# Mixture-of-experts stage: gate-up weights in four parts, and a fourth expert fixed ahead of the sorting

## The chip, the core and the metric

The program runs on one core of one Trainium2 chip. The metric is device time in microseconds (us) for one execution; lower is better. The core has five engines that run their own instruction streams and meet at semaphores: PE (matrix multiplies), DVE (vector work), ACT (activations and copies), POOL (index work, and the indirect transfers), and SP (which here only issues transfers). Sixteen DMA engines move all data between the chip's memory (HBM) and the on-chip memory; each issuing engine has a queue on them, SP's is q1, POOL's is q0, ACT's is q10.

## What is computed

Two layers of a decoder: an attention and state-space mixer, then a mixture of experts; a convolution module, then a second mixture of experts. All data is float32, there are 1024 tokens of 1024 channels. The change is in the mixture of experts, which runs once in each layer. Its reference, cut to what matters:

```python
def hierarchical_moe(h, w_group, b_group, w_expert, b_expert, w_gate_up, w_down):
    xt = h.reshape(n_tok, dm)
    g_logits = xt @ w_group + b_group                     # 4 groups
    g_sel = argmax(g_logits)
    e_logits = (xt @ w_expert + b_expert) of the group g_sel   # 8 experts in a group
    top_v, top_i = top_k(e_logits, 2)
    gate = softmax(g_logits)[g_sel] * softmax(top_v)
    eid = g_sel * 8 + top_i                               # 32 experts, 2048 (token, expert) slots
    ...                                                   # slots sorted by expert
    def expert_block(xb, e):
        gu = xb @ w_gate_up[e]                            # 1024 x 1024
        return (silu(gu[:, :512]) * gu[:, 512:]) @ w_down[e]   # 512 x 1024
    y[token] += gate * out
```

Every expert is used in both layers, so each layer reads 32 gate-up matrices of 4 MB (4.19 million bytes) and 32 down matrices of 2 MB.

## The kernel before

**Places.** `moe(k, layer)` works through 32 places, one expert each. The first `FIXED` = 3 places hold experts 0, 1 and 2 in both layers. The other 29 experts are sorted on the chip by how many tokens chose them, and the sorted rank decides the place (`place_of`), so a list of experts, `order`, has to be read before anything of place 3 can be fetched. A place has room for a fixed number of blocks of 32 tokens (`CAP`, from `capacities`): by place 3, 3, 3, 3, 2, 3, 2, 3, 2, 4, 2, 4, then 2 and 3 in turn, and 3, 3, 3, 2, 2 at the end (its last 3-block run begins at place 27), 84 blocks in all. Tokens beyond the room would go through a separate loop (`over`); with these inputs it has no turn, and with the rooms of the changed kernel none either: counted from the reference, expert 3 has 76 tokens in the first layer and 119 in the second, and the fifteenth largest of the other 28 has 60 in both.

**Work of one place on PE.** `gate_up(n)` (L1459 on) makes one block: 8 row slices `j` of the weights times 4 column groups `g`, 32 matmuls, accumulated in one PSUM bank (`GU + n % 2`). All blocks of the place follow one another; then `turn_expert` transposes the tokens of the next place; then `down(n)` (L1474 on) multiplies each block with the down weights, 16 matmuls a block. Between the two, ACT makes the SiLU (L1294), DVE multiplies and transposes (`hidden`, L1636 and L1640); behind them ACT copies the result (L1288) and POOL scatters its rows to HBM (L1356). POOL also gathers the tokens of the place four ahead (L1349).

**Buffers.** Gate-up weights have four buffers (`gu_of`), three of their own and the residual stream's (`x`), which is parked in HBM during the stage; the last four places use only three of them. Down weights have three buffers; the third holds the tables of the sorting until `over_ready`, which DVE gives at the end of `index_overflow`, behind the first `hidden`.

**SP's queue.** SP issues the loads in one fixed order, and each wait holds what stands behind it. Ahead of `order_ready` it loads the weights of places 1 and 2 (place 0 was loaded during the stage before). Then, for place q from 3 to 15: gate-up of q when the last block that uses its buffer is through (`gu_done`), then down of q - 1 when place q - 4 has finished its downs (`d_done`); from 16 on the down load stands first. At the end come the return of the parked residual stream, in layer 0 the first loads of the convolution module, and in layer 1 the loads of the scattered rows and the output.

A whole gate-up matrix is one transfer, one semaphore, and one run of 32 KB for each of the 128 partitions, since partition p holds rows 8p to 8p + 7:

```python
w_gu = I["moe_w_gate_up"][layer].rearrange("e (p k) n -> e p k n", p=P)
def load_gate_up(sp, e, p):
    sp.dma_start(wgu[p], w_gu[at(e)].rearrange("a p k n -> p (a k) n")).then_inc(gu_loaded[p], 16)
```

Of the kernel before, what the change touches and what calls it, by code (L numbers as in the profile page):

```python
# [21 lines left out]
P = 128  # L22
D = 1024
T = 1024
NT = T // P
KD = D // P
# [23 lines left out]
FIXED, FULL, LARGE = 3, 2, 13  # L50
# [3 lines left out]
TURNS, LAST_FULL = 12, 17  # L54
# [15 lines left out]
def capacities():  # L70

    n = NE - FIXED
    by_place = [3 * TB] * FIXED + [0] * n
# [960 lines left out]
def moe(k, layer):  # L1034
# [13 lines left out]
    with ExitStack() as ctx:  # L1048
# [109 lines left out]
        gu_loaded = [k.dma_sems[layer]["gu_loaded0"]] + [sem(f"gu_loaded{p}_") for p in range(1, 4)]  # L1158
# [19 lines left out]
        TRN, GU, Y = 0, 2, 6  # L1178
# [19 lines left out]
        def _(sp):  # L1198
# [9 lines left out]
            sp.wait_ge(x_parked, 16 * (SQUARED_EARLY + 1))  # L1208
            sp.wait_ge(order_ready, 1)
            down = 2  # L1210
            for q in range(FIXED, BOUND):
                e = sp.value_load(order[0:1, q:q + 1], min_val=0, max_val=NE - 1)
                if q > FIXED:
                    sp.wait_ge(gu_done, last_of[gu_user[q]] + 1)
                load_gate_up(sp, e, gu_of[q])
                if q == FIXED:
                    sp.wait_ge(over_ready, 1)
                else:
                    sp.wait_ge(d_done, last_of[q - 4] + 1)
                load_down(sp, down, (q - 1) % 3)  # L1220
                down = e
            for q in range(BOUND, NE):
# [3 lines left out]
                sp.wait_ge(gu_done, last_of[gu_user[q]] + 1)  # L1226
                load_gate_up(sp, down, gu_of[q])
# [38 lines left out]
        def _(act):  # L1266
# [17 lines left out]
            def y_evacuate(n):  # L1284
# [3 lines left out]
                act.activation(y[:, n % YB, :], ps[:, Y + n % 2, 0:D // 4], ACT.Copy).then_inc(y_ready, 1)  # L1288

            for n in range(NB):  # L1290
# [3 lines left out]
                act.activation(sg[:, n % 2, :], ps[:, GU + n % 2, 0:P], ACT.Silu).then_inc(silu_ready, 1)  # L1294
# [110 lines left out]
        def _(pe):  # L1405
# [53 lines left out]
            def gate_up(n):  # L1459
                q, tl = blocks_of[n]  # L1460
                if tl == 0:
                    pe.wait_ge(xT_ready, 2 * q + 2)
                    pe.wait_ge(gu_loaded[gu_of[q]], 16 * gu_turn[q])
                if n >= 2:
                    pe.wait_ge(hh_ready, n - 1)
                for j in range(KD):
                    for g in range(4):
                        mm = pe.matmul(ps[TB * g:TB * g + TB, GU + n % 2, 0:2 * P].rearrange("p (a f) -> p a f", a=2),  # L1468
                                       xT[:, q % 2, j, TB * tl:TB * tl + TB],
# [840 lines left out]
```

## Time and profile before

| | us |
|---|---|
| median of 3 runs | 2039.64 (2038.15 to 2040.13) |
| span of the profiled execution | 2039.7 |
| experts of layer 0, first gate-up to last down | 546.1 to 1038.1 |
| experts of layer 1, first gate-up to last down | 1504.0 to 1998.6 |
| end of the experts of layer 1 to the end of the span | 41.1 |

The span runs from the first to the last instruction of that one execution and agrees with the median to 0.1 us. Times in all rows are us from the span's start unless they are marked ns. Busy shares say how long an engine worked, not whether anything waited for it; the DMA share is that of 16 DMA engines, and it reads 1.00 to 1.03 when they are all at work all the time, since a packet's time can overlap the next one's.

### The profile page before, as it was taken

Reading aid. Unit: us, or ns where it says so; the run is one execution under the profiler, and the core shown is the slowest. Engines: PE = TensorE matmul, PEld = TensorE weight load, DVE = VectorE, ACT = ScalarE, POOL = GpSimd, SP = SyncE. Lnnn points to the kernel's source line nnn. Section 1 sums busy time; section 2 is a strip of 40 time slices with the busy share of each in tenths; the row PEclk is TensorE's granted clock in tenths of the full one; section 3 lists DMA queues with packets and bytes.
Section 4 is the critical chain, followed back from the end, with each engine's and each line's share of the span. In section 5 each row is a group of like instructions: output and inputs, shape, how many; then the busy total and the mean of one; then the engine's idle time right before and its main releaser. Section 6 shows DMA issues by size and latency. Waiting matters only on the chain. (4 is left out here: it accounts for less than half of the span.)

```text
span 2039.7 us, 46987 instructions
## 1 busy us (share of the span) xinstructions
PE 1861.9 (91%) x20566; PEld 1141.8 (56%) x20566; DVE 883.6 (43%) x1980; ACT 427.2 (21%) x965; POOL 405.6 (20%) x524
## 2 busy tenths in 40 slices
PE   7999999999699999988959999799869999999891
PEld 5677766665466666555645444345546666655551
DVE  3666666564811211111135999893271121121114
ACT  2433332345011111110123122233401111111010
POOL 2211111012122222222122011120112222212120
PEclk9999999999699999999979999899979999999996
DMA  9300000044699999999987446413589999999997
GB/s 324 81 11 1 11 10 10 0 186 168 267 426 426 427 424 427 425 425 427 421 310 195 92 103 134 108 32 134 206 332 422 425 425 426 424 426 428 425 405 276
DMA packets 94256, 541.95 MB, mean 266 GB/s; under 512 B 23366, under 2 KB 46970, under 8 KB 76392
## 3 DMA queue, kind: packets, MB, share of 16 engines
q1 hardware_dynamic: 68376, 479.13, 57.3%
q0 software_dynamic: 23040, 51.43, 9.1%
q10 hardware_dynamic: 2640, 8.44, 1.0%
q8 instruction: 160, 2.62, 0.5%
q14 instruction: 40, 0.33, 0.1%
HBM read 504.29 MB, written 43.03 MB: 268 GB/s over the span
## 5 line engine op out<-in xcount | busy, mean ns | idle before, releaser
L1636 DVE TENSOR_TENSOR acts<-acts,ps 128x128 f32<-128x128 f32 x168 | 66.1, 393 | 781.3 <-ACT acts L1294 780.9
L1356 POOL DMA_INDIRECT y_rows<-rows_in_out,yidx x168 | 166.7, 992 | 747.3 <-ACT rows_in_out L1288 720.5
L1468 PE MATMUL ps<-wgu,xT 128*32 128x256 f32 x5376 | 297.7, 381 | 9.8 <-issue 9.7
L1468 PEld LDWEIGHTS ps<-wgu,xT 128*32 128x32 f32 x5376 | 181.7, 110 | 120.9 <-issue 13.1
L1483 PE MATMUL ps<-wd,acts 128*32 128x256 f32 x3520 | 198.6, 380 | 0.0
L1468 PE MATMUL ps<-x_res,xT 128*32 128x256 f32 x2816 | 159.2, 387 | 16.6 <-issue 16.6
L1294 ACT ACTIVATE acts<-ps 128x128 f32<-128x128 f32 x168 | 46.6, 277 | 608.0 <-PE ps L1468 608.0
L1468 PE MATMUL ps<-early_gu,xT 128*32 128x256 f32 x2560 | 146.7, 389 | 7.9 <-DVE xT L1629 4.1
L1483 PEld LDWEIGHTS ps<-wd,acts 128*32 128x32 f32 x3520 | 110.9, 110 | 74.8 <-issue 6.7
L1468 PEld LDWEIGHTS ps<-x_res,xT 128*32 128x32 f32 x2816 | 96.3, 112 | 77.6 <-issue 22.5
L2232 DVE SCALAR_TENSOR_TENSOR conv<-dd,par,conv 128x256 f32<-128x256 f32 (+1 forms) x255 | 131.4, 589 | 0.2
L1288 ACT ACTIVATE rows_in_out<-ps 128x256 f32<-128x256 f32 x168 | 64.4, 384 | 304.5 <-PE ps L1483 304.5
L1468 PEld LDWEIGHTS ps<-early_gu,xT 128*32 128x32 f32 x2560 | 85.0, 113 | 66.9 <-issue 10.1
L865 PEld LDWEIGHTS ps<-m_hT,early_gu 128*128 128x128 f32 x1024 | 116.1, 192 | 4.7 <-issue 3.3
L865 PE MATMUL ps<-m_hT,early_gu 128*128 128x128 f32 x1024 | 116.9, 275 | 0.7 <-DMA early_gu<-in_w_in 0.7
L1859 PE MATMUL ps<-c_hT,early_wd 128*128 128x512 f32 x256 | 114.4, 600 | 3.4 <-ACT sig L2020 3.2
L1895 PE MATMUL ps<-w_pw,c_hT 128*128 128x512 f32 x256 | 114.4, 602 | 1.5 <-ACT c_hT L2037 1.5
L1867 PE MATMUL ps<-c_hT,early_wd 128*128 128x512 f32 x256 | 112.5, 592 | 0.0
L1483 PE MATMUL ps<-early_wd,acts 128*32 128x256 f32 x1856 | 104.7, 380 | 0.0
L919 PE MATMUL ps<-w_out_sb,m_yT 128*128 128x512 f32 x192 | 86.3, 602 | 0.0
L1859 PEld LDWEIGHTS ps<-c_hT,early_wd 128*128 128x128 f32 x256 | 49.0, 192 | 65.4 <-issue 65.0
L1867 PEld LDWEIGHTS ps<-c_hT,early_wd 128*128 128x128 f32 x256 | 48.7, 190 | 61.2 <-issue 61.2
(354 smaller groups left out, 2225.1 us busy)
## 6 DMA issues: line engine op xcount, KB each, us to landing
wgu<-in_moe_w_gate_up SPq DMA_DIRECT2D x32, 4096.0 KB, 30.8
wd<-in_moe_w_down SPq DMA_DIRECT2D x42, 2048.0 KB, 30.4
early_gu<-in_moe_w_gate_up SPq DMA_DIRECT2D x18, 4096.0 KB, 30.7
x_res<-in_moe_w_gate_up SPq DMA_DIRECT2D x14, 4096.0 KB, 28.8
early_wd<-in_moe_w_down SPq DMA_DIRECT2D x22, 2048.0 KB, 26.4
early_wd<-in_conv_w_pw SPq DMA_DIRECT2D x22, 512.0 KB, 5.5
conv<-prod POOLq DMA_DIRECT2D x20, 512.0 KB, 4.5
x_res<-x_park SPq DMA_DIRECT2D x2, 4096.0 KB, 45.9
```

The costliest lines, as they stand in the source:

```text
L865: mm = pe.matmul(ps[:, bank, (t % 4) * P:(t % 4 + 1) * P], w_x[:, j, t * P:(t + 1) * P], hT[:, j, :], start=(j == 0), stop=(j == KD - 1))
L919: mm = pe.matmul(ps[:, bank, :], attn_T[p][:, j, :] if j < 4 else yT[:, j, :], w_out[:, j, 512 * half:512 * half + 512], start=(j == 0), s ...
L1288: act.activation(y[:, n % YB, :], ps[:, Y + n % 2, 0:D // 4], ACT.Copy).then_inc(y_ready, 1)
L1294: act.activation(sg[:, n % 2, :], ps[:, GU + n % 2, 0:P], ACT.Silu).then_inc(silu_ready, 1)
L1356: pool.indirect_dma_start(out=y_quarters, out_offset=bass.IndirectOffsetOnAxis(ap=yidx[:, tl, q:q + 1], axis=0), in_=y[:, n % YB, :], in_o ...
L1468: mm = pe.matmul(ps[TB * g:TB * g + TB, GU + n % 2, 0:2 * P].rearrange("p (a f) -> p a f", a=2), xT[:, q % 2, j, TB * tl:TB * tl + TB], wg ...
L1483: mm = pe.matmul(ps[TB * g:TB * g + TB, Y + n % 2, 0:D // 4], hhT[:, n % 4, TB * j:TB * j + TB], wd[q % 3][:, j, D // 4 * g:D // 4 * g + D ...
L1636: tt(hh[:, n % 2, :].rearrange("q (k f) -> q k f", k=KF), by_k(sg[:, n % 2, :]), by_k(ps[:, GU + n % 2, P:2 * P]), ALU.mult).then_inc(hh_r ...
L1859: mm = pe.matmul(ps[:, GATE, :], wg[:, p, j, :], hT[:, j, HALF * h:HALF * h + HALF], start=(j == 0), stop=(j == KD - 1))
L1867: mm = pe.matmul(ps[:, LIN + n % 2, :], wa[:, p, j, :], hT[:, j, HALF * h:HALF * h + HALF], start=(j == 0), stop=(j == KD - 1))
L1895: mm = pe.matmul(ps[:, BACK + half, :], yT[:, j, :], w_pw2[:, j, 512 * half:512 * half + 512], start=(j == 0), stop=(j == CT - 1))
L2232: ins = dve.scalar_tensor_tensor(out=out[s], in0=dd[:, s, q + k0:q + k1], scalar=par[:, c, 2 * q - 1 + s:2 * q + s], in1=out[s] if r else ...
```

## The change

Gate-up weights are fetched as four transfers of two row slices each, with a semaphore for each part. PE runs part by part, all blocks of the place in each part, so that up to four blocks are open at a time, in four PSUM banks (`GU + n % 4`). After each part it counts `gu_part_done`, and SP may refill that part of the buffer. Expert 3 becomes a fixed place with room for four blocks; its gate-up load moves ahead of the wait for `order_ready`, and the down load of place 2 moves behind the gate-up load of place 4. The sorted experts are 28, the room is 85 blocks. On DVE `index_overflow` moves from behind the first `hidden` to ahead of it.

```diff
-FIXED, FULL, LARGE = 3, 2, 13
+FIXED_CAP = (3 * TB, 3 * TB, 3 * TB, 4 * TB)
+FIXED, FULL, LARGE = len(FIXED_CAP), 2, 12
+PARTS = 4
-TURNS, LAST_FULL = 12, 17
+TURNS, LAST_FULL = 12, 16
...
-        def load_gate_up(sp, e, p):
-            sp.dma_start(wgu[p], w_gu[at(e)].rearrange("a p k n -> p (a k) n")).then_inc(gu_loaded[p], 16)
+        part = [slice(KD // PARTS * r, KD // PARTS * (r + 1)) for r in range(PARTS)]
+
+        def load_gate_up_part(sp, e, p, r):
+            sp.dma_start(wgu[p][:, part[r], :], w_gu[at(e)][:, :, part[r], :].rearrange("a p k n -> p (a k) n")).then_inc(gu_loaded[p][r], 16)
+
+        def load_gate_up(sp, e, q):
+            user = gu_user[q]
+            for r in range(PARTS):
+                if user is not None:
+                    if r < PARTS - 1:
+                        sp.wait_ge(gu_part_done, (PARTS - 1) * user + r + 1)
+                    else:
+                        sp.wait_ge(gu_done, last_of[user] + 1)
+                load_gate_up_part(sp, e, gu_of[q], r)
...
             sp.wait_ge(x_parked, 16 * (SQUARED_EARLY + 1))
+            load_gate_up(sp, 3, 3)
             sp.wait_ge(order_ready, 1)
-            down = 2
+            down = FIXED - 1
             for q in range(FIXED, BOUND):
                 e = sp.value_load(order[0:1, q:q + 1], min_val=0, max_val=NE - 1)
-                if q > FIXED:
-                    sp.wait_ge(gu_done, last_of[gu_user[q]] + 1)
-                load_gate_up(sp, e, gu_of[q])
+                load_gate_up(sp, e, q)
                 if q == FIXED:
                     sp.wait_ge(over_ready, 1)
-                else:
-                    sp.wait_ge(d_done, last_of[q - 4] + 1)
+                    load_down(sp, 2, 2)
+                sp.wait_ge(d_done, last_of[q - 4] + 1)
                 load_down(sp, down, (q - 1) % 3)
...
-            def gate_up(n):
-                q, tl = blocks_of[n]
-                if tl == 0:
-                    pe.wait_ge(xT_ready, 2 * q + 2)
-                    pe.wait_ge(gu_loaded[gu_of[q]], 16 * gu_turn[q])
-                if n >= 2:
-                    pe.wait_ge(hh_ready, n - 1)
-                for j in range(KD):
+            def gate_up(q):
+                blocks = range(first_of[q], last_of[q] + 1)
+                pe.wait_ge(xT_ready, 2 * q + 2)
+                if q == 0:
+                    pe.wait_ge(first_gu_loaded, 16)
+                for r in range(PARTS):
+                    if q:
+                        pe.wait_ge(gu_loaded[gu_of[q]][r], 16 * (gu_turn[q] - (gu_of[q] == 0)))
+                    for n in blocks:
+                        tl = blocks_of[n][1]
+                        if r == 0:
+                            if n >= 4:
+                                pe.wait_ge(hh_ready, n - 3)
+                        for j in range(KD // PARTS * r, KD // PARTS * (r + 1)):
...
+                        if r == PARTS - 1:
+                            mm.then_inc(gu_done, 1)
+                    if r < PARTS - 1:
+                        mm.then_inc(gu_part_done, 1)
...
             place_overflow()
+            index_overflow()
             for n in range(NB):
                 q, tl = blocks_of[n]
                 hidden(n)
...
-                if n == 0:
-                    index_overflow()
```

On SP, at the head of the experts of layer 0, before (`wd` and `early_wd` are buffers of down weights; `wgu`, `early_gu` and `x_res` are the gate-up buffers; `TENSOR_LOAD order` reads the next sorted expert, `ISA` rows carry waits):

```order
L1185 DMA wd<-in_moe_w_down 128x4096
L1182 DMA wgu<-in_moe_w_gate_up 128x8192 x2
L1212 TENSOR_LOAD order
L1212 ISA x2
L1182 ISA
L1182 DMA x_res<-in_moe_w_gate_up 128x8192
L1185 DMA wd<-in_moe_w_down 128x4096
L1212 TENSOR_LOAD order
L1212 ISA x2
L1182 ISA
L1182 DMA early_gu<-in_moe_w_gate_up 128x8192
```

And the same place in the changed kernel:

```order
L1201 DMA wd<-in_moe_w_down 128x4096
L1188 DMA wgu<-in_moe_w_gate_up 128x2048 x8
L1188 DMA x_res<-in_moe_w_gate_up 128x2048 x4
L1229 TENSOR_LOAD order
L1229 ISA x2
L1188 ISA
L1188 DMA early_gu<-in_moe_w_gate_up 128x2048
L1188 ISA
L1188 DMA early_gu<-in_moe_w_gate_up 128x2048
```

The load into `x_res` has passed the first reading of `order`; a transfer writes 2048 elements (8 KB) into a partition where it wrote 8192 (32 KB); and the parts of the load into `early_gu` each have a wait of their own.

On PE, the gate-up of the second place and what surrounds it, before (names behind "waits" are those of the semaphores' numbers and can be another stage's: `s_masked` stands for `hh_ready`, `row_ready` for the load):

```order
L1468 MATMUL ps<-wgu,xT 32x256 [waits s_masked,row_ready,dve_link]
L1468 MATMUL ps<-wgu,xT 32x256 x31
L1468 MATMUL ps<-wgu,xT 32x256 [waits s_masked]
L1468 MATMUL ps<-wgu,xT 32x256 x31
L1468 MATMUL ps<-wgu,xT 32x256 [waits s_masked]
L1468 MATMUL ps<-wgu,xT 32x256 x31
```

And in the changed kernel (`waited`, `pool_link`, `act_link` and `dve_link` stand for the four parts of the load, `dt_ready` for `hh_ready`):

```order
L1488 MATMUL ps<-wgu,xT 32x256 [waits waited,dec_ready]
L1488 MATMUL ps<-wgu,xT 32x256 x7
L1488 MATMUL ps<-wgu,xT 32x256 [waits dt_ready]
L1488 MATMUL ps<-wgu,xT 32x256 x7
L1488 MATMUL ps<-wgu,xT 32x256 [waits dt_ready]
L1488 MATMUL ps<-wgu,xT 32x256 x7
L1488 MATMUL ps<-wgu,xT 32x256 [waits pool_link]
L1488 MATMUL ps<-wgu,xT 32x256 x23
L1488 MATMUL ps<-wgu,xT 32x256 [waits act_link]
L1488 MATMUL ps<-wgu,xT 32x256 x23
L1488 MATMUL ps<-wgu,xT 32x256 [waits dve_link]
L1488 MATMUL ps<-wgu,xT 32x256 x23
```

The same 96 matmuls stand in four runs of 24, three blocks of 8 in each, and every run waits for its own part of the weights.

## Rows read from the trace of the kernel before

**Rows 1.** Layer 0 in stretches: length, each engine's busy us, granted clock, DMA share, GB/s

```profile
528.00:546.00 18.00, 7.20 (x53) 5.46 (x52) 16.87 (x42) 0.51 (x1) 4.83 (x4) 0.50 0.18 50
546.00:558.00 12.00, 11.87 (x192) 6.22 (x192) 10.76 (x34) 0.56 (x2) 0.00 (x0) 0.87 0.93 375
558.00:862.00 304.00, 304.00 (x5356) 184.40 (x5352) 57.59 (x156) 36.13 (x109) 75.25 (x75) 1.00 1.01 425
862.00:1027.50 165.50, 150.31 (x2584) 92.64 (x2577) 26.72 (x72) 17.55 (x53) 34.98 (x36) 0.98 1.00 422
```

**Rows 2.** Layer 1, the stretch ahead of the experts, the same columns

```profile
1492.50:1504.00 11.50, 4.67 (x20) 4.21 (x20) 10.78 (x35) 0.00 (x0) 4.93 (x4) 0.50 0.28 82
```

**Rows 3.** PE in order of time, layer 0: start, length, instruction, idle before

```profile
546.13 12.06 PE L1468 MATMUL ps<-early_gu,xT 128*32 128x256 f32 x192 [1.96 <-DVE xT L1629]
...
564.36 10.54 PE L1468 MATMUL ps<-wgu,xT 128*32 128x256 f32 x192
...
581.05 10.54 PE L1468 MATMUL ps<-wgu,xT 128*32 128x256 f32 x192
...
682.41 14.00 PE L1468 MATMUL ps<-wgu,xT 128*32 128x256 f32 x256
...
704.29 7.09 PE L1468 MATMUL ps<-wgu,xT 128*32 128x256 f32 x128
...
1027.53 7.11 PE L1468 MATMUL ps<-early_gu,xT 128*32 128x256 f32 x128 [1.41 <-issue]
1034.43 3.66 PE L1483 MATMUL ps<-wd,acts 128*32 128x256 f32 x64
```

**Rows 4.** PE's waits, in layer 0 and then in layer 1: total, times, longest

```profile
PE ps L1468 <- issue: 15.2, 5, 5.4
...
PE ps L1468 <- issue: 15.0, 5, 3.9
```

**Rows 5.** Loads of the last place, issue to landing: 991.76, 998.10; 1949.43, 1955.77

```profile
early_gu<-in_moe_w_gate_up SPq DMA_DIRECT2D x1, 4096.0 KB, 35.7
...
wd<-in_moe_w_down SPq DMA_DIRECT2D x1, 2048.0 KB, 34.9
...
early_gu<-in_moe_w_gate_up SPq DMA_DIRECT2D x1, 4096.0 KB, 37.0
...
wd<-in_moe_w_down SPq DMA_DIRECT2D x1, 2048.0 KB, 36.1
```

**Rows 6.** DMA queues: packets, MB, share; windows 592.3:1027.5, 504:522 (two rows), 2016:2030

```profile
q1 hardware_dynamic: 7807, 169.51, 91.0%
...
q1 hardware_dynamic: 255, 6.75, 88.0%
q10 hardware_dynamic: 144, 1.05, 13.9%
...
q1 hardware_dynamic: 1589, 5.79, 102.5%
```

**Rows 7.** PE in layer 1: first transposes and last gate-up

```profile
1499.96 1.95 PE L1450 MATMUL ps<-ident,rows_in_out 128*128 128x128 f32 x8
...
1986.48 8.65 PE L1468 MATMUL ps<-early_gu,xT 128*32 128x256 f32 x128 [2.46 <-issue]
```

**Rows 8.** Gathers of layer 1, issue to landing: the first (1495.12) and the fifth (1522.19)

```profile
rows_in_out<-h_rows,hidx POOLq DMA_INDIRECT x1, 4.3
...
rows_in_out<-h_rows,hidx POOLq DMA_INDIRECT x1, 15.3
```

**Rows 9.** SP's queue in order of time, head and tail of layer 0

```profile
557.10 0.33 SPq L1185 DMA_DIRECT2D wd<-in_moe_w_down  x1
...
1000.44 33.20 SPq L1737 DMA_DIRECT2D c_rows<-in_conv_norm_g  x2
```

**Rows 10.** One transfer of 1 MB in 8 KB runs, alone: issue to landing

```profile
x_park<-x_res SPq DMA_DIRECT2D x1, 1024.0 KB, 4.5
```

More of the change, by code:

```diff
@@ L72, in capacities @@
     n = NE - FIXED
-    by_place = [3 * TB] * FIXED + [0] * n
+    by_place = list(FIXED_CAP) + [0] * n
     for nth in range(n):
@@ L1157, in moe @@
         dve_link, pool_link = sem("m_dve_link"), sem("m_pool_link")
-        gu_loaded = [k.dma_sems[layer]["gu_loaded0"]] + [sem(f"gu_loaded{p}_") for p in range(1, 4)]
+        first_gu_loaded = k.dma_sems[layer]["gu_loaded0"]
+        gu_loaded = [[sem(f"gu_loaded{p}_{r}_") for r in range(PARTS)] for p in range(4)]
+        gu_part_done = sem("gu_part_done")
         x_parked, x_back = k.dma_sems[layer]["x_parked"], k.dma_sems[layer]["x_back"]
@@ L1225, in _ @@
                 down = sp.value_load(order[0:1, q:q + 1], min_val=0, max_val=NE - 1)
-                sp.wait_ge(gu_done, last_of[gu_user[q]] + 1)
-                load_gate_up(sp, down, gu_of[q])
+                load_gate_up(sp, down, q)
             sp.wait_ge(d_done, last_of[NE - 4] + 1)
@@ L1287, in y_evacuate @@
                     act.wait_ge(stored[n % YB], 16 * (n // YB))
-                act.activation(y[:, n % YB, :], ps[:, Y + n % 2, 0:D // 4], ACT.Copy).then_inc(y_ready, 1)
+                act.activation(y[:, n % YB, :], ps[:, Y + n % YBANKS, 0:D // 4], ACT.Copy).then_inc(y_ready, 1)
             for n in range(NB):
@@ L1293, in _ @@
                     act.wait_ge(hh_ready, n - 1)
-                act.activation(sg[:, n % 2, :], ps[:, GU + n % 2, 0:P], ACT.Silu).then_inc(silu_ready, 1)
+                act.activation(sg[:, n % 2, :], ps[:, GU + n % 4, 0:P], ACT.Silu).then_inc(silu_ready, 1)
                 q = blocks_of[n][0]
@@ L1457, in turn_expert @@
                 turn_tokens(q % XB, turned)
[L1459 to L1472 removed]
+            def gate_up(q):
[12 more added lines that the diff above has]
+                        for j in range(KD // PARTS * r, KD // PARTS * (r + 1)):
+                            for g in range(4):
+                                mm = pe.matmul(ps[TB * g:TB * g + TB, GU + n % 4, 0:2 * P].rearrange("p (a f) -> p a f", a=2),
+                                               xT[:, q % 2, j, TB * tl:TB * tl + TB],
+                                               wgu[gu_of[q]][:, j, :].rearrange("p (a f) -> p a f", a=2)[:, :, P * g:P * g + P],
+                                               start=(j == 0), stop=(j == KD - 1))
+                        if r == PARTS - 1:
+                            mm.then_inc(gu_done, 1)
+                    if r < PARTS - 1:
+                        mm.then_inc(gu_part_done, 1)
             def down(n):
@@ L1478, in down @@
                     pe.wait_ge(wd_loaded[q % 3], 16 * (q // 3 + 1))
[L1479 to L1480 removed]
+                if n >= YBANKS:
+                    pe.wait_ge(y_ready, n - YBANKS + 1)
                 for j in range(KF):
                     for g in range(4):
[L1483 removed]
+                        mm = pe.matmul(ps[TB * g:TB * g + TB, Y + n % YBANKS, 0:D // 4], hhT[:, n % 4, TB * j:TB * j + TB],
                                        wd[q % 3][:, j, D // 4 * g:D // 4 * g + D // 4], start=(j == 0), stop=(j == KF - 1))
@@ L1488, in _ @@
             for q in range(NE):
-                for n in range(first_of[q], last_of[q] + 1):
-                    gate_up(n)
+                gate_up(q)
                 if q + 1 < NE:
@@ L1657, in count_overflow @@
                 cap = cap_e[:, FIXED:NE]
-                dve.memset(cap_e[:, 0:FIXED], float(CAP[0])).then_inc(dve_link, 1)
-                link.n += 1
+                for e in range(FIXED):
+                    dve.memset(cap_e[:, e:e + 1], float(CAP[e])).then_inc(dve_link, 1)
+                link.n += FIXED
                 link(ts(cap, nth[:], float(FULL + LARGE), float(TB), ALU.is_lt, ALU.mult))
```

10 lines of the change are left out of this document (2 added, 8 removed).

## The prediction

> **What bounds the kernel now.** I read the slices of the span first: DMA and PE both stand near full in the two expert stages, so the question is which of them sets the end there. The table by stretches answers it. From 558 on the DMA engines are at work all the time, 425 GB/s at a share of 1.01, and in the last third, when PE has begun to wait, nothing changes for them: 422 GB/s at 1.00 [rows 1]. PE meanwhile works without a gap for 304 us and then waits five times, 15.2 us in all, for what the trace calls "issue"; those are the loads, since the last of them ends at 1027.53, when the gate-up load issued at 991.76 has landed (991.76 + 35.7 = 1027.5) [rows 1, 3 to 5]. So PE starts with a stock of fetched experts, eats it up, and at the end runs at the pace of the loads. Per place PE needs 16.7 us for three blocks (564.36 to 581.05) and 21.9 us for four (682.41 to 704.29) [rows 3]; by the same rows two blocks take about 11.5 us, so on the mean PE is the faster of the two. **The end of a stage is therefore the landing of the last weights plus a short tail.** What is worth anything is: fewer bytes after the start, fewer idle DMA moments, a dearer or cheaper byte, and the tail. The one place where DMA has time to spare is ahead of the stage: 18 us at a share of 0.18 in layer 0, 11.5 us at 0.28 in layer 1 [rows 1, 2], while SP waits for the order of the experts.
>
> **The change, part by part**, each as a shift of the landing of the last weights, per layer.
>
> *Expert 3's gate-up load moves into that spare time.* The weights' queue moved 169.51 MB in 91.0% of 435.2 us [rows 6], 428 GB/s, so a 4.19 MB matrix is worth 9.8 us: **-9.8**. The spare time holds it in layer 0; in layer 1 it fills the stretch nearly to its end, and I come back to that.
>
> *What DMA then lacks at the start.* With four gate-up buffers full and the down buffers taken, DMA has nothing to fetch until PE releases the first part of place 0. The first gate-up takes 12.06 us where the second takes 10.54; the extra 1.5 us is the start at the lower clock (0.50 ahead of it, 0.87 over the first stretch) [rows 1, 3] and falls into the first part: 10.54 / 4 + 1.5 = 4.2 us of idle DMA. Before, the same stretch lost 7% of 12 us, 0.8 us. **+3.4** (2.6 to 4.2). From there parts come free every 2.6 us, and one takes about 2.5 us to fetch.
>
> *Expert 3's fourth block* costs PE 5.2 us, at a time when DMA waits for buffers and not the other way round; what is queued (a down load, and parts already released) covers about half. **+2.3** (0 to 5.2). Later the 85th block would cost nothing, because PE has slack.
>
> *Smaller runs.* A matrix is now moved in 512 runs of 8 KB instead of 128 of 32 KB. What a run costs beyond its bytes can be read off: in one window ACT's 8 KB runs took 0.139 x 18 us x 16 engines / 128 = 312.8 ns each, while the weights beside them (runs of 16 and 32 KB, 24 on the mean) took 307.6 ns for 8 KB; the 4 KB runs near the end of the span took 162.4 ns against 153.1 ns for 4 KB of weights [rows 6]. Taken as a fixed price per run, the first says 5.2 / (1 - 8/24) = 7.8 ns, the second 9.3 / (1 - 4/24) = 11.2 ns. An engine gets 24 more runs for each matrix: 0.19 or 0.27 us. I take 0.19, since that row has the size in question; 28 loads cost 5.3 us, of which some 0.6 fall into idle moments: **+4.7** (0, if a full queue hides the price, to 7.0).
>
> First what the trace says of cutting transfers: 512 KB transfers in a backed-up queue run at a share of 1.025, so their fixed times overlap, and I cost the cut itself at nothing [rows 6]. The Trainium skill says otherwise for a transfer by itself ("DMA: Bandwidth & Descriptors", Bandwidth): batch to 1 MiB or more, with 341 GB/s measured at 1 MB against 425 at 16 MB. By its table 28 matrices would take some 68 us more per layer, an estimate; that is the fourth rival.
>
> *Sum for the landing of the last weights:* -9.8 + 3.4 + 2.3 + 4.7 = **+0.6** per layer.
>
> *Release by parts* gives less than it seems. From place 16 on SP first waits for the downs of place q - 4, and by then all parts of that place's gate-up are long released; before, the queue is already full. I cost it at nothing beyond the start above. SP issues some 96 more transfers per layer at 0.33 us [rows 9], 32 us spread over 480, while it spends most of that time waiting. What stands behind the new waits is the down load of place 2, issued about 558.6 instead of 557.10 [rows 9], needed by PE after 591; nobody waits for it.
>
> *Blocks that finish together.* All blocks of a place now end within the last quarter of its gate-up, so SiLU, product and transpose of the first block run under the last blocks and the transposes that follow; no cost, except in the last place, which has no transposes and where the wait for the down weights hides it. `index_overflow` now stands ahead of the first block's product, under a first gate-up that hands that block over only in its last quarter; DVE is busy 10.76 of the 12 us of that stretch with the same work in another order [rows 1], so I cost it at nothing, and at up to 1.2 us, the DVE time left there, if the order does not fit.
>
> *The tail.* PE can now work on a last matrix while it lands, but the down weights of that place land 5.5 us after it (998.10 + 34.9 = 1033.0, and 1955.77 + 36.1 = 1991.9) [rows 5], so the end becomes that landing plus two downs, 3.7 us [rows 3]. Layer 1: 1998.6 becomes 1995.5 before any shift, or 1997.1 if the slow clock seen in the last gate-up (8.65 us against 7.11) hits the downs [rows 3, 7]: **-2.3** (-3.1 to -1.5). In layer 0 I count nothing: SP hangs in one issue until 1033.64 [rows 9], half a us after the last down weights, and the convolution stage starts behind what SP issues then, so its start moves with that landing.
>
> *The gathers of layer 1.* Expert 3's load now fills the stretch from 1492.5, in which the first gather is issued at 1495.12. It landed after 4.3 us, at 1499.4, 0.5 us ahead of the transposes that need it [rows 7, 8]. Beside a full queue a gather takes 15.3 us, 11 longer, with runs of 24 KB between its own; with 8 KB a third of that, 3.7, less the slack: 0 to 3.2. I take half: **+1.7**. In layer 0 the load is through before the gathers start.
>
> **Total:** +0.6 in layer 0; +0.6 + 1.7 - 2.3 = 0.0 in layer 1; the profiled execution's 2039.7 us becomes 2040.3. That execution lies 0.1 us from the median, so the prediction is 2040.3. About 0.2%, 4.1 us, is what a measurement of this kernel can tell from no change.
>
> **Rivals.** *First, the runs cost nothing:* in a full queue the price of an 8 KB run hides behind the next one. For it speaks that shares above 1.00 mean overlap; against it that the 4 KB windows deliver fewer GB/s than the weights. Then 2 x 4.7 us go: 2030.9. *Second, DMA stops being the bound:* the early load and the parts give PE so much stock that its waits vanish. 15.2 + 15.0 us of waits and 1.6 of slow clock go [rows 3, 4, 7], two blocks of 5.2 come: about 2018. Against it: DMA has had no idle moment since 558, so bytes would have to get cheaper. *Third, slower: the runs cost what the 4 KB rows say*, 11.2 ns, in the 28 loads of each layer that DMA fetches while PE waits for it: +2.3 per layer, 2044.9. It passes the bound of "slower" where a run costs over 10.3 ns. For it: it is the steadier window, over 1400 runs; against it: those runs are half the size and go partly to HBM. *Fourth, each part pays its fixed time:* a 1 MB transfer alone took 4.5 us [rows 10] where its bytes take 2.5; 84 more at 2 us would give some 170 us per layer, about 2380. Against it the 512 KB transfers above.
>
> **How the numbers follow.** Forecast 0.45 (within 0.2%: 0.38, below 0.04, above 0.03); first rival 0.26; second 0.06; third 0.20; fourth 0.03. Faster 0.04 + 0.26 + 0.06 = 0.36; same 0.38; slower 0.03 + 0.20 + 0.03 = 0.26. The range reaches to the first rival at 2030.9 and a us below, and above to the third at 2044.9 plus the upper ends of the fourth block or the gather (some 3 us): 2030 to 2048. The forecast's own range is 2034 to 2045.
>
> **What would show it.** In the changed kernel's trace: a DMA share still at 1.00 from about 618 on; the weights' queue at a lower rate, some 420 GB/s instead of 428 in its share of time; an idle DMA stretch of about 4 us right after the first gate-up starts; PE's waits moved from the gate-up to the downs (L1506), of about the same sum; the first gate-up of layer 1 later by 1 to 2 us. I am wrong if the last gate-up weights of layer 0 land before 1024 or after 1032, or if PE's waits are gone.

## Result and profile after

The changed kernel takes **2049.06 us** (median of 4 runs, 2047.34 to 2049.97) against 2039.61 us (2038.15 to 2040.13) of the kernel before on the same chip: a ratio of 1.005 with a 95% interval of 1.0036 to 1.0064. It is slower by 9.45 us; forecast was +0.6, and the upper end of the range was 2048.

The profiled execution is the fastest of the four, 2047.34 us with a span of 2045.6. In all runs that list both, the time is the span plus 1.7 to 1.9 us. So the profiled execution of the kernel before, with its span of 2039.7, was one of about 2041.5, somewhat above its median (the section on its profile put span and median side by side as if they were one measure; the predicted *change* does not depend on that). The two traces differ by 5.9 us in all; the rest of the 9.45 is where the two profiled executions lie among their runs. What the traces are good for is the place of the loss, and the sizes come from the timed runs.

Layer 0 of the changed kernel in the stretches of [rows 1], the same columns, with the end of the stage added:

```profile
528.00:546.00 18.00, 7.57 (x60) 5.84 (x64) 16.85 (x50) 0.00 (x0) 4.82 (x4) 0.50 0.70 268
546.00:558.00 12.00, 12.00 (x184) 6.25 (x180) 9.39 (x26) 0.51 (x2) 0.00 (x0) 0.80 0.60 212
558.00:862.00 304.00, 304.00 (x5372) 184.29 (x5368) 56.97 (x154) 35.80 (x109) 75.58 (x75) 1.00 1.00 411
862.00:1027.50 165.50, 157.09 (x2700) 101.90 (x2696) 28.84 (x78) 18.49 (x56) 35.53 (x36) 0.98 1.02 421
1027.50:1040.00 12.50, 9.38 (x152) 5.88 (x148) 1.38 (x4) 0.92 (x3) 0.53 (x1) 0.86 0.72 304
```

The early load is there: the first stretch moves 268 GB/s where it moved 50, and the second, in which DMA waits for the first released part, only 212 where it moved 375. Then the long stretch delivers 411 GB/s instead of 425 at a share of 1.00: 304 us at 14 GB/s less is 4.3 MB, 10 us of DMA work, as much as the early load had won. Two stretches of 12 us inside it are not full:

```profile
612.00:624.00 12.00, 12.00 (x216) 7.51 (x216) 2.01 (x6) 1.81 (x5) 5.00 (x5) 1.00 0.83 302
756.00:768.00 12.00, 12.00 (x219) 7.26 (x208) 1.27 (x4) 1.70 (x5) 4.66 (x5) 1.00 0.91 359
```

SP's weights, in the window of the first of [rows 6]: 165.40 MB in 91.0% of 435.2 us, 418 GB/s in their share of time, before 428.

```profile
q1 hardware_dynamic: 18761, 165.40, 91.0%
```

PE in order of time, layer 0, to be read beside [rows 3]:

```profile
545.21 13.34 PE L1488 MATMUL ps<-early_gu,xT 128*32 128x256 f32 x192 [1.95 <-DVE xT L1651]
...
1026.12 7.11 PE L1488 MATMUL ps<-early_gu,xT 128*32 128x256 f32 x128
1036.36 4.94 PE L1506 MATMUL ps<-wd,acts 128*32 128x256 f32 x64 [3.12 <-issue]
```

The last gate-up starts 1.4 us earlier than before and has its weights, but the last downs start 1.9 us later and wait for theirs: the last down weights, issued at 996.41, land 39.9 us later at 1036.3, where they landed at 1033.0 [rows 5]. That landing is what the prediction added up, and it moved by 3.3 us, not 0.6. From first gate-up to last downs the stage has become 2.9 us longer. PE's waits in layer 0 have all moved to the downs, and they are fewer, 11.5 us in place of the 15.2 of [rows 4]:

```profile
PE ps L1506 <- issue: 10.1, 4, 3.1
PE ps L1506 <- DVE acts L1662: 1.4, 2, 1.1
```

The first part of place 4 is issued 5.6 us after the first gate-up starts; SP's queue, layer 0:

```profile
550.78 8.34 SPq L1188 DMA_DIRECT2D early_gu<-in_moe_w_gate_up  x4
```

In layer 1 the first gate-up starts 5.85 us later than before (1509.86 instead of 1504.01), 3.2 of it brought along to the router (which starts at 1464.65 instead of 1461.47). The rest is the first gather, issued at 1498.24, which now takes 8.5 us instead of 4.3 [rows 8], and for which the transposes wait; its landing, and PE behind it:

```profile
rows_in_out<-h_rows,hidx POOLq DMA_INDIRECT x1, 8.5
```

```profile
1506.78 1.97 PE L1464 MATMUL ps<-ident,rows_in_out 128*128 128x128 f32 x8 [3.52 <-DMA rows_in_out<-h_rows,hidx]
...
1509.86 12.31 PE L1488 MATMUL ps<-early_gu,xT 128*32 128x256 f32 x192 [1.11 <-DVE xT L1651]
...
1999.90 3.66 PE L1506 MATMUL ps<-wd,acts 128*32 128x256 f32 x64 [3.15 <-issue]
```

### The profile page after: what moved, and what is told of

Same layout as the page of the kernel before. It is cut to its first block and busy times, and to the rows that moved or that the text cites. A ratio compares the mean times of both kernels' runs of the same rounds, so it can differ in the third digit from the quotient of the medians.

```text
span 2045.6 us, 47898 instructions
## 1 busy us (share of the span) xinstructions
PE 1869.3 (91%) x20758; PEld 1150.6 (56%) x20758; DVE 885.1 (43%) x1990; ACT 428.7 (21%) x969; POOL 407.3 (20%) x526
## 5 line engine op out<-in xcount | busy, mean ns | idle before, releaser
L1506 PE MATMUL ps<-wd,acts 128*32 128x256 f32 x3520 | 203.2, 386 | 15.1 <-issue 13.0
L1488 PE MATMUL ps<-early_gu,xT 128*32 128x256 f32 x3456 | 194.5, 386 | 3.1 <-DVE xT L1651 3.1
L1506 PEld LDWEIGHTS ps<-wd,acts 128*32 128x32 f32 x3520 | 115.6, 112 | 90.5 <-issue 24.1
L1488 PEld LDWEIGHTS ps<-early_gu,xT 128*32 128x32 f32 x3456 | 116.3, 112 | 78.0 <-issue 4.8
L1506 PE MATMUL ps<-early_wd,acts 128*32 128x256 f32 x1920 | 111.5, 389 | 8.0 <-issue 7.1
L1488 PE MATMUL ps<-x_res,xT 128*32 128x256 f32 x2048 | 113.1, 379 | 0.0
L1488 PEld LDWEIGHTS ps<-x_res,xT 128*32 128x32 f32 x2048 | 66.7, 110 | 43.8 <-DMA x_res<-in_moe_w_gate_up 0.2
L1506 PEld LDWEIGHTS ps<-early_wd,acts 128*32 128x32 f32 x1920 | 63.1, 112 | 49.8 <-issue 13.6
L1881 PEld LDWEIGHTS ps<-c_hT,early_wd 128*128 128x128 f32 x256 | 48.4, 190 | 64.7 <-issue 64.3
```

The lines of the kernel that those rows point to most:

```text
L1488: mm = pe.matmul(ps[TB * g:TB * g + TB, GU + n % 4, 0:2 * P].rearrange("p (a f) -> p a f", a=2), xT[:, q % 2, j, TB * tl:TB * tl + TB], wg ...
L1506: mm = pe.matmul(ps[TB * g:TB * g + TB, Y + n % YBANKS, 0:D // 4], hhT[:, n % 4, TB * j:TB * j + TB], wd[q % 3][:, j, D // 4 * g:D // 4 * ...
L1881: mm = pe.matmul(ps[:, GATE, :], wg[:, p, j, :], hT[:, j, HALF * h:HALF * h + HALF], start=(j == 0), stop=(j == KD - 1))
```

## Experiments

Twelve kernels ran, each beside the kernel before on the same chip (its medians there: 2039.57 to 2039.99). Differences between the medians of two of these kernels are uncertain by one to three us, by the spread of their runs. Where the text gives a stage's length, it is the time from the start of the first gate-up to the start of the last downs, in kernels in which these wait for the last down weights.

### 1. The size of the runs alone

The kernel before, each load in four transfers of two row slices, back to back; release and waits as before:

```diff
-            sp.dma_start(wgu[p], w_gu[at(e)].rearrange("a p k n -> p (a k) n")).then_inc(gu_loaded[p], 16)
+            for r in range(4):
+                sp.dma_start(wgu[p][:, 2 * r:2 * r + 2, :], w_gu[at(e)][:, :, 2 * r:2 * r + 2, :].rearrange("a p k n -> p (a k) n")).then_inc(gu_loaded[p], 16)
...
-                    pe.wait_ge(gu_loaded[gu_of[q]], 16 * gu_turn[q])
+                    pe.wait_ge(gu_loaded[gu_of[q]], 64 * gu_turn[q] - 48 * (gu_of[q] == 0))
```

> The kernel before, with each gate-up load issued as four transfers of 8 KB runs back to back and nothing else changed (same release, same waits, PE waits for all four). Theory A, the bytes became dearer: 28 loads a layer that DMA fetches without a pause, at 0.19 to 0.27 us each, twice: +10.6 to +15.1 us, 2050 to 2055, and the weights' queue near 418 GB/s in its share of time instead of 428. Theory B, the new order of loads costs the time (DMA without work at the start, the fourth block) and the runs next to nothing: at most +3, below 2043, the queue still near 428.

Measured: 2051.27 us, ratio 1.006 (1.0047 to 1.0073), **+11.7** (9.6 to 14.9 by the interval). Theory A. Then the same with two transfers of four slices, 16 KB runs (`range(2)` and `4 * r:4 * r + 4` above, 32 and 16 in the wait):

> The kernel before with each gate-up load issued as two transfers of 16 KB runs, nothing else changed. A fixed price per run (8 more runs an engine and matrix where the 8 KB kernel has 24 more): a third of its +11.7, +3.9, 2043.5. If the price appears only at 8 KB: no change, 2039 to 2040.5; if it is as large as at 8 KB: 2051.

Measured: 2043.43 us, ratio 1.0016 (1.0007 to 1.0025), **+3.8** (1.4 to 5.1): a third, as a fixed price per run has it. SP's queue over 660 to 960, all of it deep in the saturated part: packets, MB, share. The kernel before:

```profile
q1 hardware_dynamic: 5390, 116.84, 91.0%
```

With 16 KB runs:

```profile
q1 hardware_dynamic: 7992, 116.36, 91.3%
```

With 8 KB runs:

```profile
q1 hardware_dynamic: 13097, 115.10, 91.5%
```

That is 428, 425 and 419 GB/s in the queue's share of 300 us. A run has two prices here. *In the whole kernel's time:* 11.7 us over 29 loads in two layers is 0.20 us a matrix, over 24 more runs an engine 8.4 ns (6.9 to 10.7 by the interval); 3.8 us the same way, over 8 more runs, 8.2 ns. *In the queue's own time* it is dearer: at 428 GB/s the 115.10 MB would have taken 268.9 us of the queue's 300, and they took 274.5, 5.6 us more for some 487 more packets an engine, 11 to 12 ns each. The packets of the three traces over this stretch say the same: 1219 ns on the mean for 32 KB, 616 for 16 KB and 314 for 8 KB, so that each run more costs 12 ns. By that the 8 KB kernel should have lost 16.7 us and the 16 KB kernel 5.6. The shares of all queues together rise at the same time, 100.9, 101.0 and 101.3%, so packets overlap more: 0.4% of some 470 us in each of two layers is 3.8 us, an estimate, and most of the difference for 8 KB. Both rows of the prediction are near: its 7.8 ns to what arrives in the kernel's time, its 11.2 ns to what a packet takes.

### 2. The number of transfers alone

The same kernel, cut by partitions, so that the runs keep their 32 KB:

```diff
-                sp.dma_start(wgu[p][:, 2 * r:2 * r + 2, :], w_gu[at(e)][:, :, 2 * r:2 * r + 2, :].rearrange("a p k n -> p (a k) n")).then_inc(gu_loaded[p], 16)
+                sp.dma_start(wgu[p][32 * r:32 * r + 32, :, :], w_gu[at(e)][:, 32 * r:32 * r + 32, :, :].rearrange("a p k n -> p (a k) n")).then_inc(gu_loaded[p], 16)
```

> The kernel before, with each gate-up load issued as four transfers of 32 partitions each, so that a transfer has 1 MB but its runs keep their 32 KB. It tells the number of transfers from the size of the runs. Theory A (size of the runs): no change, 2039 to 2041. Theory C (each transfer has a price of its own, of 0.05 us or more, or 32 partitions spread worse over the DMA engines): 84 more transfers a layer at 0.05 us, +8 us, 2048 or more.

Measured: a ratio of 1.4514 (1.4437 to 1.459); the profiled execution took 2976.78 us. It tells nothing of the number of transfers, because transfers to 32 partitions are slow, for a reason that no run here shows: the four of experiment 1 are as many, and ran at 419 GB/s. The stretch 660 to 960 in the kernel before:

```profile
660.00:960.00 300.00, 289.21 (x5048) 176.97 (x5040) 53.28 (x142) 34.12 (x103) 71.94 (x72) 0.99 1.01 426
```

And with loads of 32 partitions:

```profile
660.00:960.00 300.00, 154.03 (x2255) 93.63 (x2247) 22.92 (x60) 15.30 (x46) 33.13 (x33) 0.77 1.01 195
```

The DMA engines are busy all the time in both, but move 195 GB/s instead of 426. The Trainium skill ("DMA: Bandwidth & Descriptors", Rules for kernel authors) says to use 128 partitions and 1 MiB or more for a transfer; here 1 MiB was kept and the partitions were not. By time alone runs and transfers are not told apart: experiment 1's prices go with 8 and 24 more runs, but 1 and 3 more transfers stand in the same ratio (0.20 us a matrix is also 67 ns a transfer). That the price lies with the runs rests on its packets, whose own time grew with each cut.

### 3. Each half of the change alone

The four parts with three fixed experts and the loads in the order of before, against the changed kernel:

```diff
-FIXED_CAP = (3 * TB, 3 * TB, 3 * TB, 4 * TB)
-FIXED, FULL, LARGE = len(FIXED_CAP), 2, 12
+FIXED_CAP = (3 * TB, 3 * TB, 3 * TB)
+FIXED, FULL, LARGE = len(FIXED_CAP), 2, 13
-TURNS, LAST_FULL = 12, 16
+TURNS, LAST_FULL = 12, 17
-            load_gate_up(sp, 3, 3)
-                    load_down(sp, 2, 2)
-                sp.wait_ge(d_done, last_of[q - 4] + 1)
+                else:
+                    sp.wait_ge(d_done, last_of[q - 4] + 1)
```

> The four parts alone: fetch, use and release in four parts as in the changed kernel, but three experts fixed and the capacities and the order of loads of the kernel before. Theory A: the runs' +10.6 to +15.1, less the tail of layer 1 (1.5 to 3.1): +7.5 to +13.6, 2047 to 2053. Theory B: the tail alone, -1.5 to -3.1, some 2037.

Measured: 2049.72 us, ratio 1.0054 (1.0041 to 1.0067), +10.2. Theory A. This kernel has the changed kernel's four PSUM banks and its order of `index_overflow` too; it is no slower than the kernel with the 8 KB runs alone, so no cost of either shows. The fourth expert with whole loads, again against the changed kernel:

```diff
-PARTS = 4
+PARTS = 1
```

> The fourth fixed expert alone: the changed kernel with one part, so loads of 32 KB runs, used and released whole, block by block. Both theories: its load goes ahead of the stage (-9.8), but DMA then has nothing to fetch until the whole of place 0 is released, 12 us after the stage starts (+11.2 against the 0.8 that were lost before), and the fourth block adds 0 to 5.2: +1.4 to +6.6 a layer, and layer 1's first gather runs beside a load of 32 KB runs, +3.5 to +11: 2046 to 2064. If the end were set by PE and not by the landing of the last weights, the start would not matter: 2030 to 2040.

Measured: 2049.46 us, ratio 1.0057 (1.0044 to 1.007), +9.9. Both halves lose 10 us, and together they lose 9.45. So the fourth expert with its early load brings almost nothing when it joins the parts (-0.7, not told from zero), where the prediction had -6.5 for it. The second kernel's trace shows the two troubles that its expectation named: DMA waits for the whole of place 0,

```profile
540.00:552.00 12.00, 9.56 (x90) 6.48 (x94) 11.21 (x35) 0.10 (x1) 2.86 (x3) 0.59 0.34 97
```

and layer 1's first transposes wait 5.82 us for the first gather.

### 4. The gather

Of expert 3's early load one part goes ahead, three behind the first gather:

```diff
-            load_gate_up(sp, 3, 3)
+            load_gate_up(sp, 3, 3, 0, 1)
+            sp.wait_ge(gathered[0], 16)
+            load_gate_up(sp, 3, 3, 1)
```

> The changed kernel, but of expert 3's early load only the first part is issued ahead of the stage; its other three parts wait until the first gather has landed. Theory A (layer 1's stage starts late because the first gather runs beside this load, and the delay is kept to the end): the gather lands after 4 to 5 us again instead of 8.5, layer 1's first gate-up starts 3.5 us earlier against its router, the whole -3.5 us, 2045.6. Theory B (the end of the stage is the landing of the last weights, and the late start is taken in by PE's slack): no change, 2049. A third way: the held parts push the next loads back, +2 to +5.

Measured: 2046.48 us, ratio 1.0032 (1.002 to 1.0044), 2.6 less than the changed kernel. Theory A. The gather, and PE in layer 1, which no longer waits for it:

```profile
rows_in_out<-h_rows,hidx POOLq DMA_INDIRECT x1, 4.8
```

```profile
1506.72 1.97 PE L1466 MATMUL ps<-ident,rows_in_out 128*128 128x128 f32 x8
1510.76 13.05 PE L1490 MATMUL ps<-early_gu,xT 128*32 128x256 f32 x192 [2.07 <-DVE xT L1653]
```

These times can't be set beside the changed kernel's as they stand: this execution is the slowest of its six, and its router started at 1469.17. Counted from PE's work just ahead of the transposes (1505.00 here, 1501.37 in the changed kernel), the first gate-up comes 5.8 us later here and 8.5 there, 2.7 us saved, as much as the whole.

### 5. The fourth block, taken away and doubled

Three blocks for expert 3:

```diff
-FIXED_CAP = (3 * TB, 3 * TB, 3 * TB, 4 * TB)
+FIXED_CAP = (3 * TB, 3 * TB, 3 * TB, 3 * TB)
```

> The changed kernel with three blocks for expert 3 instead of four. In layer 1 expert 3 has more tokens than three blocks hold, so the overflow loop works there and the whole is longer by some tens of us; only layer 0, where three blocks hold them, is compared. Theory A (PE is the slower one over the first places, so the fourth block's 5.2 us come back as idle DMA): the idle stretches of the DMA engines at 612 to 648 and at 756 to 768 go, and the last down weights of layer 0 land 4 to 5.8 us earlier than in the changed kernel, at 1030.5 to 1032.3 instead of 1036.3. Theory B (the idle stretches come from the new order of loads, the down load of place 2 behind the parts of place 4): both stay, landing at 1035 to 1037.

The whole took 2121 us, one execution, with the overflow loop behind layer 1's stage. The last down weights of layer 0 landed by 1032.7, 3.7 us earlier: theory B is out, and A is missed by a little. The first stretch that idled is now full, and the second nearly:

```profile
612.00:624.00 12.00, 12.00 (x230) 7.19 (x226) 0.49 (x2) 1.05 (x3) 3.75 (x4) 1.00 1.02 419
756.00:768.00 12.00, 12.00 (x216) 7.30 (x212) 2.36 (x6) 1.33 (x4) 2.65 (x4) 1.00 0.99 408
```

First gate-up and last downs of layer 0, then the same of layer 1:

```profile
545.95 12.06 PE L1488 MATMUL ps<-early_gu,xT 128*32 128x256 f32 x192 [1.95 <-DVE xT L1651]
...
1032.67 5.35 PE L1506 MATMUL ps<-wd,acts 128*32 128x256 f32 x64 [2.99 <-issue]
...
1506.25 13.18 PE L1488 MATMUL ps<-early_gu,xT 128*32 128x256 f32 x192 [1.11 <-DVE xT L1651]
...
1993.06 5.22 PE L1506 MATMUL ps<-wd,acts 128*32 128x256 f32 x64 [3.00 <-issue]
```

The stages are 486.7 and 486.8 us long, against 491.2 and 490.0 in the changed kernel: the block is worth 4.4 and 3.2 us. (The first gate-up runs partly at the lower clock, for 12.06 to 13.34 us; counted from its end the block is worth 3.2 and 4.1, 7.3 in all instead of 7.6.) A single trace is thin for that, so the suspected cost was doubled too, with a fourth block for expert 2:

```diff
-FIXED_CAP = (3 * TB, 3 * TB, 3 * TB, 4 * TB)
+FIXED_CAP = (3 * TB, 3 * TB, 4 * TB, 4 * TB)
```

> The changed kernel with a fourth block for expert 2 as well: the suspected cost, doubled. Theory A (a block too many in the first places reaches the end of the stage, 3.2 to 4.4 us a layer by the trace with three blocks): +6.4 to +8.8, 2055.5 to 2058. Theory B (PE's 15 us of waits at the end of each stage take the block in, and the changed kernel lost its time elsewhere): at most +2, 2049 to 2051.

Measured: 2059.04 us (2058.46 to 2059.21), ratio 1.0094 (1.0077 to 1.011): **+10.0** on the changed kernel, 5.0 a layer, a little more than theory A had. Its stages:

```profile
545.82 13.35 PE L1488 MATMUL ps<-early_gu,xT 128*32 128x256 f32 x192 [1.95 <-DVE xT L1651]
...
1042.23 5.35 PE L1506 MATMUL ps<-wd,acts 128*32 128x256 f32 x64 [3.00 <-issue]
...
1516.62 12.65 PE L1488 MATMUL ps<-early_gu,xT 128*32 128x256 f32 x192 [1.11 <-DVE xT L1651]
...
2011.93 5.35 PE L1506 MATMUL ps<-wd,acts 128*32 128x256 f32 x64 [3.01 <-issue]
```

496.4 and 495.3 us: 5.3 more in each layer, the whole PE time of a block (16.7 for three, 21.9 for four [rows 3]), although PE waits some 10 us for weights at the end of the same stage.

### 6. Is an idle stretch of DMA a loss?

One constant moves the two four-block places from 10 and 12 to 16 and 18 (on top of experiment 4):

```diff
-AHEAD = 3
+AHEAD = 6
```

> The kernel with the held parts (e_hold), and the two places of four blocks moved from 10 and 12 to 16 and 18, by one constant. Theory A (DMA idles wherever PE has a long place while all buffers are full, so the lull at 756 belongs to the four-block places there; by place 16 DMA no longer has all buffers full): the lull of 1.7 to 2.1 us a layer goes, the whole 2 to 4 us under e_hold's 2046.5, 2042.5 to 2044.5. Theory B (the lull only moves): the same as e_hold, 2046 to 2047.

Measured: 2046.65 us, ratio 1.0035 (1.0021 to 1.0048), not told from experiment 4. The lull did go, and none came up elsewhere in layer 0:

```profile
756.00:768.00 12.00, 12.00 (x216) 7.29 (x212) 2.37 (x6) 1.33 (x4) 3.04 (x3) 1.00 1.01 419
```

Theory A was right on its cause and wrong on its price, which was too high to begin with: in experiment 4's own trace the share in this stretch is 0.93, a lull of 1 us and not of 1.7 to 2.1. From the end of the first gate-up to the last downs the stages are 0.5 and 0.75 us shorter than there (478.0 and 477.5 us against 478.4 and 478.2). Some 1.2 us in all is less than the timed runs can tell, so they don't answer the question: neither that this lull was free nor that it was paid is shown.

A share below 1 can also mean that some of the sixteen engines have run ahead of the others. That shows in the kernel before. Its last down weights land at 1033.0 [rows 5]; 4 MB of the parked stream stand behind them in the same queue, SP's queue there:

```profile
998.10 0.33 SPq L1185 DMA_DIRECT2D wd<-in_moe_w_down  x1
998.48 0.46 SPq L1231 DMA_DIRECT2D x_res<-x_park  x1
```

And yet the engines are busy for only 0.63 of the 4 us up to 1032:

```profile
1028.00:1032.00 4.00, 4.00 (x80) 2.95 (x76) 0.41 (x2) 0.28 (x1) 0.00 (x0) 1.00 0.63 263
```

By the sizes of the packets in these 4 us one or two engines still fetch down weights (16 KB), seven or eight the parked stream (32 KB, after the last gate-up weights have landed), and six on the mean fetch nothing, so they have done both. The landing at 1033.0 is that of the slowest engines: the last 16 KB packet ends at 1032.3.

### 7. Parts only where the release needs them

Parts for places 0 to 7 and 31, cut loads for 3 to 7 and 31, whole loads elsewhere, and the held load of experiment 4. The two lists decide by place in how many parts PE goes through it (`use`) and its load is cut (`cut`), and a load waits for the parts of the buffer's user that it overwrites:

```diff
+IN_PARTS = [0, 1, 2, 3, 4, 5, 6, 7, 31]
+LOAD_PARTS = [3, 4, 5, 6, 7, 31]
...
+        use = [PARTS if q in IN_PARTS else 1 for q in range(NE)]
+        cut = [PARTS if q in LOAD_PARTS else 1 for q in range(NE)]
```

> The changed kernel with parts only where the early release needs them: places 0 to 7 and 31 are used in parts, the loads of places 3 to 7 and 31 are cut in four, all other loads are whole with 32 KB runs and released whole; expert 3's last three parts wait for the first gather as in the run above. Theory A (prices add up: 22 of 28 dear loads a layer become cheap again, 22/28 of the 11.7 us that the runs alone cost, and the gather's 3.5): 2049.1 - 9.2 - 3.5 = 2036.4, between 2031 and 2038. Theory B (release by parts is worth something all along the stage): 2040 to 2046, with idle DMA stretches that the changed kernel does not show.

Measured: 2046.28 us, ratio 1.0029 (1.002 to 1.0038), as much as experiment 4 alone. Theory A fell: the cheaper loads brought nothing on balance. The stretches behind the four-block place show where much of it went:

```profile
612.00:624.00 12.00, 12.00 (x216) 7.30 (x212) 2.73 (x8) 2.09 (x6) 5.00 (x5) 1.00 0.87 326
624.00:636.00 12.00, 12.00 (x216) 7.28 (x212) 2.82 (x8) 1.22 (x4) 0.97 (x1) 1.00 0.65 248
```

Place 8 is loaded whole, so it waits for all of place 4, and the second stretch, 421 GB/s in the changed kernel, is down to 248. By their shares the two stretches are idle for 5.8 us together, 3.8 more than in the changed kernel; theory A had 4.6 a layer from the cheaper loads. Two parts with 16 KB runs, all of expert 3's load behind the gather, and the four-block places at 16 and 18 were the next attempt, against experiment 4:

```diff
-PARTS = 4
+PARTS = 2
-AHEAD = 3
+AHEAD = 6
-            load_gate_up(sp, 3, 3, 0, 1)
             sp.wait_ge(gathered[0], 16)
-            load_gate_up(sp, 3, 3, 1)
+            load_gate_up(sp, 3, 3)
```

> Two parts instead of four (16 KB runs, release by halves), all of expert 3's load behind the first gather, and the four-block places at 16 and 18. Theory A (a fixed price per run: 8 more runs an engine and matrix instead of 24; release by halves costs 2 to 3 us of idle DMA a layer): 2044 - 7.8 + 4 to 6 = 2040 to 2042, about the kernel before. Theory B (quarters are needed for the release, as in e_few): 2044 to 2047. If release by parts and the early load were both worth more than their prices: below 2037.

Measured: 2040.34 us (ratio 1.0007, 0.9998 to 1.0016): level with the kernel before, as theory A said. It is the best of the kernels with a fourth fixed expert, and no gain.

### 8. The tail

The kernel before with parts in place 31 alone, by the same two lists (on the kernel of experiment 3 with the parts alone, which then loads, uses and releases all other places as before):

```diff
+IN_PARTS = [31]
+LOAD_PARTS = [31]
```

> The kernel before with parts in the last place alone: place 31's load cut in four and used part by part as it lands, nothing else. If the tail is worth what the prediction said: -1.5 to -3.1 us, all in layer 1, 2036.5 to 2038.1. If the landing of the last down weights moves back as the last gate-up load gets dearer, or slow clock eats it: within 0.5 of the kernel before.

Measured: 2039.31 us, ratio 0.9996 (0.9987 to 1.0005). In the trace the stage of layer 1 does end earlier (its last downs start at 1989.78 instead of 1994.94, from the same start), but the last rows then take longer to reach HBM, 7.4 us from the issue of the last scatter instead of 4.5, and the loads that read them wait for that. Why they take longer is not shown. In the kernel before, POOL issues the last scatter and SP the first of these loads 5.5 us later:

```profile
1999.30 0.98 POOL L1356 DMA_INDIRECT y_rows<-rows_in_out,yidx  x1 [0.74 <-ACT rows_in_out L1288]
2004.82 0.33 SPq L1259 DMA_DIRECT2D early_gu<-y_rows  x1
```

With parts in the last place, 8.7 us later:

```profile
1994.15 0.98 POOL L1378 DMA_INDIRECT y_rows<-rows_in_out,yidx  x1 [0.75 <-ACT rows_in_out L1310]
2002.88 0.33 SPq L1281 DMA_DIRECT2D early_gu<-y_rows  x1
```

## Why the prediction was wrong

Most of the mechanism that it described ran: the early load, idle DMA until the first part is released, a lower rate of the weights' queue (418, "some 420"), PE's waits moved to the downs, a later layer 1. Two of its signs did not come: the DMA share does not stay at 1.00 from 618 on (0.91 at 756 to 768), and layer 1's stage is later by 2.65 us, beside what came from layer 0, and not by 1 to 2. Its sign of being wrong stayed silent: the last part of the last gate-up weights landed at 1031.1 (issued at 995.9, 35.2 us), between 1024 and 1032, 3.6 us later than before where 0.6 was forecast; that window was too wide to catch this loss. What failed is the size of the terms, all towards the dear end at once. Both layers together, in us:

| term | predicted | measured | by |
|---|---|---|---|
| early load, less the idle start | -12.8 | -10.8 (-11.5 from the end of the first gate-up) | stages of the kernel with three blocks (486.7, 486.8) against the parts alone (492.5, 491.9) |
| fourth block | +4.6 | +7.6 (10 when doubled) | experiment 5 |
| smaller runs | +9.4 | +11.7 (9.6 to 14.9) | experiment 1 |
| first gather of layer 1 | +1.7 | +2.6 | experiment 4 |
| tail of layer 1 | -2.3 | -1.6, not told from 0 | parts alone against 8 KB runs alone; experiment 8 |
| sum | +0.6 | +9.5 | the whole: +9.45 |

Each measured term is uncertain by one to three us, so that the sums meet so closely is luck; that the terms carry the loss is not.

**The step that failed first is the fourth block.** The prediction let queued loads cover half of it, 2.3 of 5.2 us a layer, and named no row for the half. It costs 3.2 to 5.3. PE has no slack in the first places: it is the slower of the two there, 16.7 to 21.9 us a place, where the 6.29 MB of a place take DMA 15.0 us at 418 GB/s. The early load has put DMA a matrix further ahead, so it has filled every buffer, and what PE loses DMA loses too: the idle stretches at 612 and 756 go when the block goes. The 10 us that PE waits at the end are waits for DMA, so they can't repay it.

**The early load** brought less because DMA stood idle for longer. The prediction took 3.4 us for it (4.2 less 0.8 lost before). In the kernel with three blocks the share is 0.65 over the 12 us from 546, 4.2 us idle, and in the parts alone it is 1.00, nothing idle. In the changed kernel's own trace the first part came free 5.6 us after the start, not 4.2, as the first gate-up ran at the lower clock for longer.

**The runs** cost 8.2 to 8.4 ns in the kernel's time, not far from the 7.8 of the sum, but in part by luck: a packet pays 12, as the 4 KB row had it, and a part of that hides behind other packets. The prediction preferred the 8 KB row also because the 4 KB runs go partly to HBM; the 8 KB runs of its row go there as well (`h_rows` is a tensor in HBM). The third rival, 11.2 ns, makes 14.0 us of this term, which the interval does not rule out; what it adds to the sum is 4.6 us, half of what was missing. The deduction for idle moments (0.6 a layer) is below what experiment 1 can tell. The first rival (runs cost nothing) is out by experiment 1, the fourth (each part pays a fixed time, 2380) by the result itself: with 1 MB transfers in a full queue the weights moved at 418 GB/s, so the 341 GB/s that the table of the Trainium skill has for 1 MB ("DMA: Bandwidth & Descriptors", Bandwidth) does not hold for transfers queued as here, and the measurement decides. PE as the bound, the second, is out: PE waits 11.5 us a layer.

**The gather** took 8.5 us, 4.2 longer, and PE waited 3.5 for it; the prediction had worked out 3.7 longer and a wait of 0 to 3.2, and took the middle. **The tail** was worked out to the last downs only; the scatters behind them, on which the last loads wait (experiment 8), were left out.

**The range** took in the fourth block or the gather at its upper end, beside the third rival, but not the block, the runs and the gather together. These three may have gone the same way for one reason (an argument, not a measurement): each is what happens when a full queue or a full set of buffers meets something more.

No kernel here beats the kernel before by more than can be measured.

## What to carry to other kernels

Fetching early wins only as much as the next buffer that comes free allows: where all buffers are full, the engine that empties them sets the pace of the transfers, and work added to it there is paid in full, however long it waits at the end. In a saturated queue count the contiguous runs: here 12 ns of a packet's time, of which 8 reached the kernel's time, 2% of the rate between 32 and 8 KB. And when a range is put together from unknown costs, ask whether one condition makes them all dear at once.

## What was not expected of the hardware

Transfers of 1 MB to 32 partitions moved 195 GB/s with all DMA engines busy, less than half of the 426 of the same bytes over 128 partitions. The sixteen engines are out of step at the end of a long full queue, by so much that in the kernel before some have done the 4 MB behind a load before others have finished the load (experiment 6). And an indirect gather issued behind queued loads takes longer the larger their runs are. In a stage with a full queue (660 to 960 of layer 0) the median gather takes 23.6 us in the kernel before, 12.1 beside 16 KB runs and 10.4 beside 8 KB runs, for the same loads:

```profile
rows_in_out<-h_rows,hidx POOLq DMA_INDIRECT x20, 23.6
...
rows_in_out<-h_rows,hidx POOLq DMA_INDIRECT x19, 12.1
...
rows_in_out<-h_rows,hidx POOLq DMA_INDIRECT x19, 10.4
```
